# 96 instead of 128 slots for the experts of rank 3 and 4, packed in parts of 128 columns

### Which function is being tuned?

```python
SEQ, D_MODEL, N_EXPERTS, TOP_K, D_FF_EXPERT = 256, 1024, 8, 2, 3584

def swiglu(x, w1, w3, w2):
    return (jax.nn.silu(x @ w1) * (x @ w3)) @ w2

def moe_swiglu(x, w_router, w1, w3, w2):
    bn, s, d = x.shape
    t = x.reshape(bn * s, d)
    logits = (t @ w_router).astype(jnp.float32)
    top_val, top_idx = lax.top_k(logits, TOP_K)
    top_w = jax.nn.softmax(top_val, axis=-1)
    combine = jnp.sum(jax.nn.one_hot(top_idx, N_EXPERTS, dtype=jnp.float32) * top_w[..., None], axis=1)
    out = jnp.zeros_like(t)
    for e in range(N_EXPERTS):
        out = out + combine[:, e:e + 1].astype(t.dtype) * swiglu(t, w1[e], w3[e], w2[e])
    return out.reshape(bn, s, d)
```

### Which lines change?

For the experts of rank 3 and 4, the 14 quads become 7 rounds of four heavy and four light sets. These two experts get 96 slots (`CAP_M`) instead of 128, and `many` is also set if the third expert by rank has more than 96 tokens. A round's slots, 4 x 96 + 4 x 64 = 640, are laid end to end and cut in five parts of 128 columns. Tokens are now the stationary side in all five; two parts mix sets in four pieces of 32 columns, three have two pieces of 64. All five parts are transposed. The outputs of a heavy set have 96 rows. The experts of rank 1 and 2 keep the old code.

```diff
+CAP_M = 96
+N_FULL = 2
+ROUNDS = QUADS // 2
+
+
+PIECES = [[(0, 0, 32, 0), (0, 32, 32, 32), (0, 64, 32, 64), (1, 0, 32, 96)],
+          [(1, 32, 64, 0), (2, CAP, 64, 64)],
+          [(3, CAP, 64, 0), (4, 0, 64, 64)],
+          [(4, 64, 32, 0), (5, 0, 32, 32), (5, 32, 32, 64), (5, 64, 32, 96)],
+          [(6, CAP, 64, 0), (7, CAP, 64, 64)]]
+FIRST_USE = [(0, 1), (2,), (3, 4), (5,), (6, 7)]
+COL_OF = [0, 96, 192, 256, 320, 416, 512, 576]
+LAST_PART = [0, 1, 1, 2, 3, 3, 4, 4]
+
+
+def parts_before(p, r=0):
+    return 3 * QUADS * N_FULL + 5 * (ROUNDS * (p - N_FULL) + r)
+
+
+def turns_before(p, r=0):
+    return QUADS * N_FULL + 5 * (ROUNDS * (p - N_FULL) + r)
+
+
+def cap_of(p):
+    return CAP if p < N_FULL else CAP_M
...
+        act_cols = scr[:, 4096:4736]
+        act_u, sg_u = ([b[:, 0, :], b[:, 1, :], c] for b, c in ((act_h, act_l), (sg_h, sg_l)))
...
                     for j, u in enumerate((0, 3, 1, 0)):
-                        if j == 2 and p:
+                        if j == 1 and p > N_FULL:
+                            pe.wait_ge(sems("turn_out"), turns_before(p - 1, ROUNDS - 1) + 4)
+                        if j == 2 and p > N_FULL:
+                            pe.wait_ge(sems("moe_act"), parts_before(p))
+                        elif j == 2 and p:
                             act_of(p - 1, QUADS - 1, 1)
...
+                def hidden_packed(p, r, i):
+
+
+                    w = {}
+                    for s_, _, _, _ in PIECES[i]:
+                        n = set_at(p, 2 * r, s_)
+                        if s_ in FIRST_USE[i]:
+                            landed(pe, n)
+                        w[s_] = slot(n)[:, 0:2 * KD * P].rearrange("p (u k f) -> p u k f", u=2, k=KD)
+                    if i == 2 and r == 0:
+                        pe.wait_ge(sems("spread_out"), p)
+                    for k in range(KD):
+                        for s_, lo, width, row_ in PIECES[i]:
+                            last = mm(bank[i % 3][row_:row_ + width, 0:2 * P].rearrange("p (u f) -> p u f", u=2),
+                                      hg[:, k, lo:lo + width], w[s_][:, :, k, :], start=(k == 0), stop=(k == KD - 1))
+                    last.then_inc(sems("moe_hidden"), 1)
+
+                def turn_packed(p, r, i):
+
+                    pe.wait_ge(sems("moe_act"), parts_before(p, r) + i + 1)
+                    pe.wait_ge(sems("turn_out"), turns_before(p, r) + i)
+                    if i == 4 and r == ROUNDS - 1 and p < N_HEAVY - 1:
+                        pe.wait_ge(sems("gathered_act"), 4 * (p + 1) + 2)
+                    nc.tensor.transpose(bank[3][:, 0:P], act_u[i % 3], ident[:, :]).then_inc(sems("turn_full"), 1)
+
+                def output_packed(p, r, s_):
+
+                    n = set_at(p, 2 * r, s_)
+                    pe.wait_ge(sems("turn_out"), turns_before(p, r) + LAST_PART[s_] + 1)
+                    if r == 0 and s_ == 0:
+                        pe.wait_ge(sems("scatter_out"), 4 * p)
+                    for hh in range(2):
+                        last = mm(bank[4 + hh][0:CAP_M, :], act_cols[:, COL_OF[s_]:COL_OF[s_] + CAP_M],
+                                  slot(n)[:, 2 * KD * P + hh * 512:2 * KD * P + (hh + 1) * 512],
+                                  start=(r == 0 and s_ == 0), stop=(r == ROUNDS - 1 and s_ == 5))
+                    release(last, n)
+
+                def output_pair(p, r, s0):
+
+                    pe.wait_ge(sems("turn_out"), turns_before(p, r) + LAST_PART[s0 + 1] + 1)
+                    for hh in range(2):
+                        for i in range(2):
+                            n = set_at(p, 2 * r, s0 + i)
+                            last = mm(bank[6 + hh][i * CAP_L:(i + 1) * CAP_L, :],
+                                      act_cols[:, COL_OF[s0 + i]:COL_OF[s0 + i] + CAP_L],
+                                      slot(n)[:, 2 * KD * P + hh * 512:2 * KD * P + (hh + 1) * 512],
+                                      start=(r == 0 and s0 == 2), stop=(r == ROUNDS - 1 and s0 == 6))
+                            if hh:
+                                release(last, n)
+
...
-                                last = mm(bank[4 + 2 * t + hh][:, :], spread[:, u, t * P:(t + 1) * P],
-                                          yg[:, hh * 512:(hh + 1) * 512], start=(u == 0), stop=(u == 1))
+                                rows_ = slice(0, P if u else cap_of(p))
+                                last = mm(bank[4 + 2 * t + hh][:, :], spread[rows_, u, t * P:(t + 1) * P],
+                                          yg[rows_, hh * 512:(hh + 1) * 512], start=(u == 0), stop=(u == 1))
                             last.then_inc(sems("scatter_full"), 1)
 
                 all_out()
                 for p in range(N_HEAVY):
                     pe.wait_ge(sems("gathered_dve"), 4 * (p + 1))
                     pe.wait_ge(sems("gathered_act"), 4 * (p + 1))
-                    for q in range(QUADS):
+                    for r in range(ROUNDS if p >= N_FULL else 0):
+                        hidden_packed(p, r, 0)
+                        if r:
+                            output_pair(p, r - 1, 6)
+                        else:
+                            scatter(p - 1)
+                        hidden_packed(p, r, 1)
+                        turn_packed(p, r, 0)
+                        hidden_packed(p, r, 2)
+                        output_packed(p, r, 0)
+                        turn_packed(p, r, 1)
+                        hidden_packed(p, r, 3)
+                        turn_packed(p, r, 2)
+                        output_packed(p, r, 1)
+                        turn_packed(p, r, 3)
+                        output_pair(p, r, 2)
+                        hidden_packed(p, r, 4)
+                        if r == ROUNDS - 1 and p < N_HEAVY - 1:
+                            gather(p + 1)
+                        output_packed(p, r, 4)
+                        output_packed(p, r, 5)
+                        turn_packed(p, r, 4)
+                    for q in range(QUADS if p < N_FULL else 0):
                         hidden_heavy(p, q, 0)
                         if q:
                             output_light(p, q - 1)
                         output_heavy(p, q, 1)
                         turn_light(p, q)
                     spread_turns(p)
-                    output_light(p, QUADS - 1)
+                    if p < N_FULL:
+                        output_light(p, QUADS - 1)
+                    else:
+                        output_pair(p, ROUNDS - 1, 6)
                 scatter(N_HEAVY - 1)
...
+                def act_packed(p, r, i):
+
+                    dve.wait_ge(sems("moe_silu"), parts_before(p, r) + i + 1)
+                    v.tensor_tensor(act_u[i % 3], sg_u[i % 3], bank[i % 3][:, P:2 * P], ALU.mult
+                                    ).then_inc(sems("moe_act"), 1)
+
+                def turned_packed(p, r, i):
+
+                    dve.wait_ge(sems("turn_full"), turns_before(p, r) + i + 1)
+                    v.tensor_copy(act_cols[:, i * P:(i + 1) * P], bank[3][:, 0:P]).then_inc(sems("turn_out"), 1)
+
+                def early_update(i):
+
+                    t, hh = i // 2, i % 2
+                    hs = slice(hh * 512, (hh + 1) * 512)
+                    v.tensor_tensor(yacc[:, t, hs], yacc[:, t, hs], gate[:, 1, hs], ALU.mult
+                                    ).then_inc(sems("sum_gated"), 1)
+                    dve.wait_ge(sems("sum_gated"), i + 1)
+                    v.tensor_tensor(x[:, t, hs], x[:, t, hs], yacc[:, t, hs], ALU.add
+                                    ).then_inc(sems("sum_added"), 1)
+
...
                 g.done(v.scalar_tensor_tensor(out=most, in0=rank_top[:, N_HEAVY:N_HEAVY + 1], scalar=float(CAP - CAP_L),
                                               in1=rank_top[:, 0:1], op0=ALU.add, op1=ALU.max))
+                g.done(v.scalar_tensor_tensor(out=most, in0=rank_top[:, N_FULL:N_FULL + 1], scalar=float(CAP - CAP_M),
+                                              in1=most, op0=ALU.add, op1=ALU.max))
                 g.done(v.tensor_scalar(many, most, CAP + 0.25, None, ALU.is_gt), "many_ready")
                 gathered(0)
                 to_ranks(rcomb, combx)
 
                 g.done(v.tensor_reduce(room, by_rank[:, 0:N_HEAVY, :].rearrange("p r e -> p e r"), AX, ALU.add))
-                g.done(v.tensor_scalar(room, room, float(CAP - CAP_L), CAP_L - 0.5, ALU.mult, ALU.add))
+                g.done(v.tensor_reduce(onehot, by_rank[:, 0:N_FULL, :].rearrange("p r e -> p e r"), AX, ALU.add))
+                g.done(v.tensor_tensor(room, room, onehot, ALU.add))
+                g.done(v.tensor_scalar(room, room, float(CAP_M - CAP_L), CAP_L - 0.5, ALU.mult, ALU.add))
...
-                    for q in range(QUADS):
+                    for r in range(ROUNDS if p >= N_FULL else 0):
+                        act_packed(p, r, 0)
+                        if r == 0:
+                            scattered(p - 1)
```

(27 more changed lines are left out.)

### What does the profiler show before the change?

The page is one execution under the profiler, slowest core; times in us unless marked ns, Lnnn a source line. Parts: engine busy times, 40 slices in busy tenths (PEclk is TensorE's granted clock), DMA queues, the critical chain, the costliest instruction groups (busy, mean ns, idle before and its releaser), DMA issues.

```text
span 2496.8 us, 31026 instructions
## 1 busy us (share of the span) xinstructions
PE 2355.4 (94%) x13042; PEld 1664.4 (67%) x13042; DVE 687.3 (28%) x1473; ACT 330.2 (13%) x855; POOL 10.0 (0%) x36
## 2 busy tenths in 40 slices
PE   2999999998899999999999999998999999589999
PEld 2776777785666666676676666556677766456776
DVE  5662133443200010001001110135522224662222
ACT  1311000311000000000000000110211120241111
POOL 0000000000000000000000000000000000000000
PEclk9989999998899999999999999988999999699999
DMA  9743577400899979997998899922044443103440
GB/s 408 280 155 135 205 306 305 184 27 9 342 390 379 378 306 377 381 377 313 380 378 355 328 387 382 381 99 104 1 155 153 155 169 127 76 1 152 152 151 17
DMA packets 55406, 584.24 MB, mean 234 GB/s; under 512 B 6256, under 2 KB 6640, under 8 KB 8432
## 3 DMA queue, kind: packets, MB, share of 16 engines
q1 hardware_dynamic: 53424, 577.73, 58.3%
q10 hardware_dynamic: 1856, 4.68, 0.5%
HBM read 581.34 MB, written 1.05 MB: 233 GB/s over the span
## 4 chain that ended last, share of the span: by engine, by line
PE 89%; DVE 8%; ACT 1%; issue 1%; DMA 1%; SPq 0%; DVEq 0%; ACTq 0%
PE bank L769 18%; PE bank L887 17%; PE bank L783 9%; PE bank L898 8%; PE bank L914 8%; PE bank L583 7%; PE bank L605 5%; PE bank L931 4%; PE bank L741 4%; PE bank L556 1%; PE bank L566 1%; PE bank L876 1%; PE bank L954 1%; DMA ring<-in_stream 1%; DVE proj L1394 1%
## 5 line engine op out<-in xcount | busy, mean ns | idle before, releaser
L769 PE MATMUL bank<-h_t,ring 128*128 128x256 f32 x2112 | 468.1, 380 | 2.5 <-DVE h_t L1358 1.7
L769 PEld LDWEIGHTS bank<-h_t,ring 128*128 128x128 f32 x2112 | 402.2, 191 | 83.6 <-issue 28.7
L887 PEld LDWEIGHTS bank<-scr,ring 128*128 128x128 f32 x3584 | 410.6, 192 | 63.8 <-issue 63.8
L887 PE MATMUL bank<-scr,ring 128*128 128x128 f32 x3584 | 425.6, 277 | 2.4 <-issue 2.4
L1731 DVE TENSOR_TENSOR scr<-bank,scr 128x128 f32<-128x128 f32 x168 | 48.9, 291 | 765.6 <-ACT scr L2351 765.6
L783 PE MATMUL bank<-ring,proj 128*128 128x512 f32 x528 | 237.4, 592 | 0.2
L898 PE MATMUL bank<-ring,scr 128*128 128x512 f32 x448 | 216.2, 605 | 0.0
L914 PE MATMUL bank<-ring,scr 128*64 128x256 f32 x1792 | 205.7, 382 | 0.0
L914 PEld LDWEIGHTS bank<-ring,scr 128*64 128x64 f32 x1792 | 123.7, 137 | 99.1 <-issue 42.5
L1585 DVE SCALAR_TENSOR_TENSOR proj<-bank,cols,proj 128x254 f32<-128x254 f32 (+1 forms) x176 | 76.7, 477 | 347.2 <-ACT proj L2330 342.6
L783 PEld LDWEIGHTS bank<-ring,proj 128*128 128x128 f32 x528 | 100.2, 190 | 100.3 <-issue 94.9
(11 more groups left out here) (414 smaller groups left out, 1507.1 us busy)
## 6 DMA issues: line engine op xcount, KB each, us to landing
ring<-in_stream SPq DMA_DIRECT2D x366, 1536.0 KB, 8.1
gate<-in_b_ada ACTq DMA_DIRECT2D x3, 512.0 KB, 10.2
x<-in_x ACTq DMA_DIRECT2D x1, 1024.0 KB, 12.0
out<-x SPq DMA_DIRECT2D x4, 256.0 KB, 2.0
cols<-in_cols SPq DMA_DIRECT2D x1, 965.5 KB, 6.3
ws<-in_sgu_w ACTq DMA_DIRECT2D x2, 256.0 KB, 7.0
proj<-in_b_ada ACTq DMA_DIRECT2D x1, 512.0 KB, 4.2
gate<-in_final_g ACTq DMA_DIRECT2D x1, 512.0 KB, 3.7
```

The source lines that it names most:

```text
L769: last = mm(b[:, u * T:(u + 1) * T], w[:, u, k, :], h_t[:, k, :], start=(k == 0), stop=(k == KD - 1))
L887: last = mm(bank[i][:, u * CAP:(u + 1) * CAP], w[:, u, k, :], hg[:, k, 0:CAP], start=(k == 0), stop=(k == KD - 1))
```

### How fast was the old version?

| what | value |
|---|---|
| median of 3 runs (lowest to highest) | 2491.12 us (2490.77 to 2497.73) |
| the profiled execution's own time | 2498.62 us |
| its span | 2496.8 us, 31026 instructions |
| TensorE matmuls busy (PE) | 2355.4 us (94%) |
| TensorE weight loads busy (PEld) | 1664.4 us (67%) |
| VectorE busy (DVE) | 687.3 us (28%) |
| ScalarE busy (ACT) | 330.2 us (13%) |
| mean granted TensorE clock | 0.97 of full |
| read from HBM | 581.34 MB, 233 GB/s over the span |
| chain of waits that ended last | PE 89%, DVE 8%, ACT 1% |

### What was expected?

TensorE was taken to bound the experts' stage, with the weight stream capping the gain at 28 us over 14 rounds; less 4 us for late transfers, 2491 - 24 = 2467 us, range 2456 to 2483 us.

### Did it help?

About level: a run takes 0.36% more time than it did.

The changed kernel took 2504.68 us (median of 18 runs, 2497.42 to 2521.21), the kernel before 2497.27 us over 18 runs beside them (2489.3 to 2500.84). The ratio is 1.0036 with an interval of 1.0022 to 1.005: slower by 0.4%, where 1% faster was forecast. The profiled execution took 2512.7 us, its span is 2510.9 us, 14.1 us more than before. That execution is 8 us above the median of its kernel, so what its trace shows of waits may be more than the median execution has. The packed stage, from its first part to the last scatter, runs from 1125.2 to 1626.1 us, 500.8 us; the same stretch before ran from 1127.8 to 1612.5 us, 484.8 us. So the stage grew by 16.0 us in this pair of executions, a little more than the spans did; the rest of the kernel took 1.9 us less.

A forecast was written before the change was run, and what follows sets the result against it.

The forecast's parts named there:

- What packing does to TensorE's work: Rounds of rank 3 and 4 experts: one hidden part fewer, three transposes more, about 30 us instead of 33.1 us.
- pieces that run only two at a time: Mixed parts: 7.2 us each, 7.2 us more per round against 3 us saved, about 2550 us; slower overall had chance 0.09.
- 4 us term: Weight ring in the packed rounds: slots held a little longer, so 4 us taken off the gain for transfers starting late.
- The cap of the stream: Weight loads of packed rounds: about 405 GB/s at most, 31.1 us per round, capping the gain at 2.0 us per round, 28 us.

### Why was the prediction wrong?

The change made the kernel 0.4% slower, and the main cause is that the order of steps in a packed round keeps the ring slots of its first weight sets for longer: transfers into these slots start late, TensorE waited 44.2 us for weights in the packed stage, and the hidden matmuls behind the longer of these waits took 18 us more. That took more than the 49 us of work that packing saved. With the same instructions in an order that frees the first slot of a round of eight sets after 11 us instead of 16.8 us, the kernel took 2466.2 us (ratio 0.990) with 11.8 us of waits; with that order kept and only the freeing signals moved back, 2539.5 us (ratio 1.015) with 60.0 us of waits; its first slot comes free after 16.7 us of work, later still than the 14.6 us of work (16.8 us with a wait) of the changed kernel.

- **What packing does to TensorE's work.** Forecast: five hidden parts for six, three more transposes, 30 us per round for 33.1 us. This was right, on the low side: 29.6 us without waits. In the two parts of a round that mix sets, four pieces of 32 columns run side by side: 64 of their matmuls took 3.66 us, 32 of 64 columns 3.67 us. The forecast's way to a slower kernel, pieces that run only two at a time, did not happen; the kernel became slower by another way, which the forecast had seen as a 4 us term. The Trainium skill, page "TensorEngine Tiling (Array Packing)", section "When to Use Tiling", gives four column tiles for a left side of 32 columns and two for 64; by that rule, the trace agrees, with 3.66 against 3.67 us.
- **The cap of the stream.** Forecast: about 405 GB/s, from 401 GB/s at a share of 0.98, so 31.1 us per round at best. This was somewhat low. With the packed kernel's amount of work in the old order (half of every second heavy contraction left out) the DMA engines held 420 GB/s at a share of 1.00 over 190 us, eight sets took 29.5 us, and TensorE had no wait for the stream. The cap alone would have allowed a clear gain (that kernel took 2448.3 us, ratio 0.984), so it is not what failed. The Trainium skill, page "DMA: Bandwidth & Descriptors", section "Where 436 GB/s comes from", puts the ceiling of the fabric at 435 GB/s; the 420 and 423 GB/s of these traces lie under it. The same section has transfers between HBM and SBUF bound at about 358 GB/s on the side of the HBM; these loads from HBM by one core went above that, and the measurement decides.
- **The step that failed: "slots of the ring are held a little longer ... so I take off 4 us for transfers that start late".** The 4 us were worked out from no row. The order of the steps gives the times for which slots are held: a heavy set of the kernel before gave its slot back 11 us after its first matmul (3.7 + 1.9 + 3.7 + 1.8 us); the packed order kept the first set for 16.8 us, the second for 22.4 us and two light ones until 24.4 us into the round (2.1 us less each without the wait in that round), in a ring with 7 slots for rounds of 8 sets. Near the end of that the DMA engines moved 70 GB/s at a share of 0.30. The waits for weights came to 44.2 us, not 4 us. That bandwidth alone does not explain them is shown by the packed kernel with a sixth of the bytes left out, which still waited 18.0 us at a DMA share of 0.87.
- **What was missing: the price of a wait.** The forecast counted a wait as its own length. A wait of 3.10 us was followed by a part of 5.08 us instead of 3.67 us, with the granted clock at 0.69 for 4.5 us after 1.00 ahead of the wait. Over the stage that is 18 us (274.5 us of hidden parts against 256.8 us in the reordered kernel, where none was slowed), and all of it lies behind the ten longest of the 22 waits, 2.23 to 3.55 us each. Shorter waits cost their own length only: in the reordered kernel (11.8 us of waits, the longest 1.6 us) and in the one with fewer bytes (18.0 us, the longest 1.7 us) no part was slowed. The Trainium skill, page "TensorE: Matmul & The Clock Gate", section "What's actually happening", says that "the default state is throttled, and activity releases the throttle"; by that rule, the trace agrees, with the 0.69 behind an idle TensorE.

The sum: -49 us of work, +44 us of waits, +18 us of slower matmuls, +13 us in all; the stage was 16.0 us longer in the profiled pair, and 3 us stay open. In the medians the kernel was 7.4 us, 0.4%, slower. What remains in the kernel of 2466.2 us is 11.8 us of waits, all but 0.2 us of them ahead of parts that mix sets; whether another order or a ring of more slots would remove them was not tried.

### What carries over to other kernels?

When a change reorders work that is fed by a ring of buffers, write down for each buffer the time from its first use to its release, and for the transfer that follows it the time from that release to its need; here, with the DMA engines at a share of 0.93 before the change, a first release that came 6 us later was too much. A step that makes a buffer free belongs as early as its inputs allow, ahead of work that only fills others: here that choice alone was worth 1.3% (ratio 0.990 instead of 1.004). And a long wait of TensorE in a dense stage should be priced with the slower matmuls behind it: here ten waits, 29.2 us together, brought 18 us more, while the twelve shorter ones, 15.0 us together, brought nothing more.

### What did the runs show of the hardware?

- The DMA engines held 420 GB/s into one core for 190 us with transfers of 1.5 MB, above what the busiest stretch of the kernel before had suggested (401 GB/s at 0.98).
- Behind one TensorE wait of 3.10 us the granted clock was 0.69 over 4.5 us, after 1.00 ahead of it; in the same trace a wait of 2.12 us was followed by a part of 3.67 us, as without a wait. With the late release of slots one wait of 2.09 us was followed by a part of 5.36 us and one of 2.16 us by a part of 3.67 us, so the length of the wait alone does not decide it.
- Matmuls on pieces of 32 columns followed each other at 57 ns, weight loads alongside (64 in 3.66 us), against 115 ns for pieces of 64 columns (32 in 3.67 us), so the narrower pieces lost nothing.
